# Expert outputs summed row by row through DRAM in place of a combining stage

## The chip, the cores and the metric

One core of a Trainium2 chip. The metric is the time of one execution in microseconds (us) on the device, here as the median of several runs.

## What is computed

The kernel is one step of a hybrid decoder layer: mixers (gated linear attention and differential attention), then a residual addition, then a mixture of experts with its own residual addition. The change lies in the experts. Of the reference (1024 prompt tokens and 32 sample tokens, D = 1024, 32 experts of inner width 512, the two best experts of a group for each token):

```python
gates = g_gate * jax.nn.softmax(top_v, axis=-1)
eidx = g[:, None].astype(jnp.int32) * EXPERTS_PER_GROUP + top_i.astype(jnp.int32)
def run(args):                      # one block of 128 slots of one expert
    xblk, ei = args
    h = jax.nn.silu(xblk @ w1[ei]) * (xblk @ w3[ei])
    return h @ w2[ei]
yb = lax.map(run, (xb, blk_expert)).reshape(cap, d)
contrib = yb[dest] * gate_s[:, None].astype(yb.dtype)
return jnp.zeros((n, d), yb.dtype).at[tok_s].add(contrib)
...
hp = hp + hier_moe(rms_norm(hp, norm2[l]), ...)
hs = hs + hier_moe(rms_norm(hs, norm2[l]), ...)
```

1056 tokens with two experts each are 2112 rows, 66 for an expert on the mean. An expert's rows fill the first slots of its block of 128.

## The kernel before

The program runs its stages one after the other: `project` (line 429), `mixers` (1012), `merge_and_route` (1782), `experts` (2227), `combine` (2601). Every float32 product is made of three products of a high and a low part (`products`, line 2266), so weights and rows are split first: ScalarE writes the high part (`high13` 2306, `high2` 2312), VectorE subtracts it from the whole to get the low part (`low13` 2309, `low2` 2315, `low_rows` 2318, `low_hidden` 2321).

In `project`, GpSimd fills the blocks of 16 spare experts in the DRAM tensor `ys_d` with zeros (617). `merge_and_route` leaves the residual rows h in SBUF (`k.h`, which lies in `cat`), stores the normed rows to the DRAM tensor `xn_d`, and ends with a routing block (2151): VectorE finds the slot of each token's two assignments, TensorE turns that into `order` (the token of each slot of each block), and VectorE computes `slots` and `gates`.

`experts` has one round for each expert. In round e TensorE makes the up and gate products of expert e (48 matmuls), turns the rows of expert e + 1 (`turn_rows`, 2276), makes the down products of expert e - 1 (24 matmuls) and turns the hidden of expert e (`turn_hidden`, 2288). Beside it VectorE goes through `split2` (four `low2` for the down weights), `split13` (eight `low13` for the next expert), `times_up` (2327), `low_rows` and `low_hidden`; ScalarE makes the high parts, the silu, the casts of turned rows and hidden, and copies the output of the down products to `e_y` (`keep_y`, 2330). SP loads the weights (`load13`, `load2`) into single buffers as soon as their last reader is through, and stores `e_y` to `ys_d`. GpSimd waits until the rows of an expert are turned, copies the next column of `order` to `e_row` (2387), and gathers the next rows into `e_x` (2390), a single buffer. No scheduler is at work: each engine runs its list in the order written, and semaphores tie the lists.

`combine` gathers, for each tile of 128 tokens, the two rows of `ys_d` that belong to each token (GpSimd, 2619), adds them to h with their gates (VectorE, 2628 and 2631) and stores the tile (SP, 2639 and 2641).

Of the kernel before, what the change touches and what calls it, by code (L numbers as in the profile page):

```python
# [37 lines left out]
SPARE = 16  # L38
EARLY = 2
# [5 lines left out]
def constant_table():  # L45
# [54 lines left out]
    put("token", ids)  # L100
# [328 lines left out]
def project(nc, k, io):  # L429
# [36 lines left out]
    with ExitStack() as ctx:  # L466
# [14 lines left out]
        zeros = k.cat[:, KD, W:D]  # L481

# [40 lines left out]
        s_zero, s_spare, s_back = sem("p_zero"), sem("p_spare"), sem("p_back")  # L523
# [3 lines left out]
        with nc.Block() as block:  # L527
# [84 lines left out]
            def _(pool):  # L612
                pool.memset(zeros, 0.0).then_inc(s_zero, 1)
                pool.wait_ge(s_zero, 1)
                pool.wait_ge(s_acc, 2)
                spare = k.ys[EXPERTS * BLOCK:(EXPERTS + SPARE) * BLOCK].rearrange("(p b) (j n) -> p (b j) n", p=P, n=W)
                pool.dma_start(spare, zeros.unsqueeze(1).to_broadcast([P, SPARE * (D // W), W])).then_inc(s_spare, 16)
# [6 lines left out]
                pool.wait_ge(s_spare, 16)  # L624
# [1083 lines left out]
class Choosing:  # L1708
# [52 lines left out]
    def places(self, t, ranks):  # L1761
# [11 lines left out]
        for i in range(t.start, t.stop):  # L1773
            for j in range(2):
                dve.tensor_scalar(self.hot[:, j, i, :], routing(k, "places"), self.shift[:, j, i:i + 1], routing(k, "token")[:, i:i + 1],
                                  ALU.is_equal, ALU.mult)
# [5 lines left out]
def merge_and_route(nc, k, io):  # L1782
# [3 lines left out]
    with ExitStack() as ctx, ExitStack() as merging:  # L1786
# [37 lines left out]
        s_ch, s_st = sem("m_ch"), [sem("m_st0"), sem("m_st1")]  # L1824
        x_rows = io["x_prompt"][0].rearrange("(i p) d -> i p d", p=P)
# [11 lines left out]
        with nc.Block() as block:  # L1837
            @block.sync
            def _(sp):
# [32 lines left out]
                sp.wait_ge(s_first, 32)  # L1872
                sp.wait_ge(s_st[0], 16 * 5)
# [263 lines left out]
        merging.close()  # L2137
        k.first_h13 = k.held.enter_context(nc.sbuf_tensor("first_h13", [P, 2, KD, DE], F32R, side="right"))
# [5 lines left out]
        slot_f = sb("r_slot_f", [P, 2, T])  # L2144
        spare_f, spare_e = sb("r_spare_f", [1, SPARE, E]), sb("r_spare_e", [1, SPARE])
        whose = sb("r_whose", [P, 2, T, E + SPARE], F32R)
        gsum = sb("r_gsum", [P, 2, T])
        q_cnt, q_extra, q_start, q_whose, q_ot = sem("q_cnt"), sem("q_extra"), sem("q_start"), sem("q_whose"), sem("q_ot")
        COUNT, START, SUM = 1, 2, 3

        with nc.Block() as block:
            @block.vector
            def _(dve):
# [16 lines left out]
                for j in range(2):  # L2170
# [8 lines left out]
                chain.link(dve.scalar_tensor_tensor(out=slot_f[:], in0=block_of[:], scalar=float(BLOCK), in1=shift[:], op0=ALU.mult, op1=ALU.add))  # L2179
                dve.tensor_copy(k.slots[:], slot_f[:])  # L2180
# [8 lines left out]
                dve.tensor_copy(k.order[:], k.ps[:, SUM, 0:E + SPARE])  # L2189
# [4 lines left out]
                chain.link(dve.reciprocal(k.gates[:, 0, :], gsum[:, 0]))  # L2194
                choosing.tt(k.gates[:, 1, :], k.gates[:, 0, :], best[:, 3, :], ALU.mult)
# [10 lines left out]
            def _(pe):  # L2206
# [8 lines left out]
                for j in range(2):  # L2215
                    pe.wait_ge(q_whose, j + 1)
                    for i in range(T):
                        n = rows_of(i)
                        mm = pe.matmul(k.ps[:, SUM, 0:E + SPARE], hot[0:n, j, i, :], whose[0:n, j, i, :], start=j + i == 0,
                                       stop=j == 1 and i == T - 1)  # L2220
                mm.then_inc(q_ot, 1)

# [4 lines left out]
def experts(nc, k, io):  # L2227
# [4 lines left out]
    with ExitStack() as ctx:  # L2232
# [6 lines left out]
        w2 = sb("e_w2", [P, HB, D])  # L2239
        h2, l2 = sb("e_h2", [P, HB, D], F32R), sb("e_l2", [P, HB, D], F32R)  # L2240
        row = sb("e_row", [P, 1], U32)
        x = sb("e_x", [P, D])
# [3 lines left out]
        y = sb("e_y", [P, D])  # L2246
        s_w13, s_w2 = [sem("e_w13_0"), sem("e_w13_1")], sem("e_w2_")
        s_row, s_go, s_gp, s_x = sem("e_row_"), sem("e_go"), sem("e_gp"), sem("e_x_")
# [77 lines left out]
        def times_up(dve):  # L2326
            return dve.tensor_tensor(hid[:], hid[:], k.ps[:, 3, :], ALU.mult)
# [403 lines left out]
```

## Time and profile before

| what | value |
|---|---|
| median of 3 runs | 1903.62 us (1902.86 to 1907.18) |
| span of the profiled execution | 1898.6 us, 37282 instructions |
| TensorE busy | 1635.4 us (86% of the span) |
| VectorE busy | 1292.4 us (68%) |
| ScalarE busy | 855.2 us (45%) |
| GpSimd busy | 383.0 us (20%) |
| DMA | 585.89 MB, mean 309 GB/s |

The span runs from the first to the last instruction that the profile holds; the runs are timed from outside, and their median is 5.0 us longer than the span of the profiled execution. Shares are means over stages with different limits: the projection, the mixers, the merging and routing up to some 1245 us, the experts up to some 1851 us, and the combining to the end. In the rows below PE is TensorE, PEld its weight loads, DVE VectorE, ACT ScalarE, POOL GpSimd, and SPq and POOLq the DMA queues of SP and GpSimd.

### The profile page before, as it was taken

What the parts mean: (1) busy time and instruction counts of PE and PEld (TensorE: products, weight loads), DVE (VectorE), ACT (ScalarE), POOL (GpSimd) and SP (SyncE); (2) the same over time, 40 slices, a digit from 0 to 9 for tenths busy, and PEclk for the clock granted to TensorE, in tenths of its full rate; (3) what the DMA queues carried; (4) which work ended last, traced back from release to release, by engine and by line L of the source; (5) the groups of instructions that cost most, each with busy time, mean ns of one, the idle gap of its engine ahead of it and who ended that gap; (6) DMA issues with size and microseconds to landing.
All of it is one profiled execution on the core that took longest, in us unless ns stands there. A gap on an engine that the chain in (4) does not pass through costs nothing. (4 is left out here: it accounts for less than half of the span.)

```text
span 1898.6 us, 37282 instructions
## 1 busy us (share of the span) xinstructions
PE 1635.4 (86%) x15058; PEld 1277.9 (67%) x15058; DVE 1292.4 (68%) x1743; ACT 855.2 (45%) x1358; POOL 383.0 (20%) x353
## 2 busy tenths in 40 slices
PE   6879899999478889688889699659999999999990
PEld 3647676788357777456656488448888888888870
DVE  6447342044668787679885555678898898898854
ACT  5341302132122323243434554337878787787750
POOL 0002122200213333223333000001121112221203
PEclk8989999999568999899999899869999999999995
DMA  9539599713878999999999624069999999999947
GB/s 339 186 112 359 220 347 375 292 50 127 303 263 336 383 352 419 384 344 365 379 369 382 247 89 157 28 240 358 400 410 410 403 410 405 410 409 406 407 183 285
DMA packets 108656, 585.89 MB, mean 309 GB/s; under 512 B 14673, under 2 KB 20081, under 8 KB 55537
## 3 DMA queue, kind: packets, MB, share of 16 engines
q0 software_dynamic: 46608, 304.43, 42.0%
q1 hardware_dynamic: 61920, 279.59, 37.5%
q8 instruction: 101, 1.65, 0.3%
q14 instruction: 27, 0.21, 0.0%
HBM read 538.00 MB, written 45.97 MB: 308 GB/s over the span
## 5 line engine op out<-in xcount | busy, mean ns | idle before, releaser
L2309 DVE TENSOR_TENSOR e_l<-first_w,first_h 128x1024 fp32r<-128x1024 f32 x256 | 294.7, 1218 | 9.7 <-ACT first_h L2306 7.4
L2306 ACT CAST first_h<-first_w 128x1024 fp32r<-128x1024 f32 x248 | 242.9, 1053 | 43.0 <-DMA first_w<-in_w_gate 28.2
L2268 PE MATMUL ps<-first_h,e_xh 128*128 128x512 f32 x512 | 205.4, 401 | 3.6 <-DVE e_xl L2318 3.6
L2269 PE MATMUL ps<-e_l,e_xh 128*128 128x512 f32 x512 | 203.0, 396 | 0.0
L2270 PE MATMUL ps<-first_h,e_xl 128*128 128x512 f32 x512 | 200.9, 392 | 0.0
L644 PE MATMUL ps<-wh,xh 128*128 128x512 f32 (+1 forms) x432 | 183.8, 426 | 6.2 <-DVE wl L879 6.2
L2387 POOL COPY e_row<-order 128x1 uint32 x32 | 81.0, 2530 | 513.8 <-PE ps L2276 417.3
L645 PE MATMUL ps<-wl,xh 128*128 128x512 f32 (+1 forms) x432 | 174.8, 405 | 0.0
L646 PE MATMUL ps<-wh,xl 128*128 128x512 f32 (+1 forms) x432 | 174.6, 404 | 0.0
L2315 DVE TENSOR_TENSOR e_l<-e_w,e_h 128x1024 fp32r<-128x1024 f32 x128 | 148.2, 1220 | 8.1 <-ACT e_h L2312 8.1
L387 DVE STREAM_TRANSPOSE first_w<-first_w 128x2048 f32<-128x2048 f32 x53 | 121.4, 2298 | 6.5 <-DMA first_w<-in_cache_k,rows 6.3
L2312 ACT CAST e_h<-e_w 128x1024 fp32r<-128x1024 f32 x128 | 125.0, 1061 | 0.0
L2268 PEld LDWEIGHTS ps<-first_h,e_xh 128*128 128x128 f32 x512 | 97.4, 190 | 25.8 <-DVE e_xl L2318 2.8
L2270 PEld LDWEIGHTS ps<-first_h,e_xl 128*128 128x128 f32 x512 | 96.9, 189 | 22.0
L2269 PEld LDWEIGHTS ps<-e_l,e_xh 128*128 128x128 f32 x512 | 97.4, 190 | 19.0
L2268 PE MATMUL ps<-e_h,e_hh 128*128 128x512 f32 x256 | 105.0, 410 | 3.4 <-DVE e_l L2315 3.4
L644 PEld LDWEIGHTS ps<-wh,xh 128*128 128x128 f32 (+1 forms) x432 | 80.3, 186 | 39.5 <-issue 15.5
L387 DVE STREAM_TRANSPOSE d_ring<-d_ring 128x2048 f32<-128x2048 f32 x43 | 98.6, 2299 | 10.6 <-DMA d_ring<-in_cache_k,rows 10.4
L2270 PE MATMUL ps<-e_h,e_hl 128*128 128x512 f32 x256 | 102.5, 400 | 0.0
L2269 PE MATMUL ps<-e_l,e_hh 128*128 128x512 f32 x256 | 102.4, 400 | 0.0
L646 PEld LDWEIGHTS ps<-wh,xl 128*128 128x128 f32 (+1 forms) x432 | 80.1, 185 | 24.0 <-issue 2.7
L262 PE MATMUL ps<-first_w,d_qb 128*32 128x128 f32 x1696 | 65.8, 305 | 35.0 <-DVE first_w L387 34.0
(363 smaller groups left out, 3203.6 us busy)
## 6 DMA issues: line engine op xcount, KB each, us to landing
e_w<-in_w_down SPq DMA_DIRECT2D x32, 2048.0 KB, 9.0
first_w<-in_w_up SPq DMA_DIRECT2D x62, 1024.0 KB, 7.9
first_w<-in_w_gate SPq DMA_DIRECT2D x62, 1024.0 KB, 10.9
cat<-in_w_in SPq DMA_DIRECT2D x8, 2048.0 KB, 13.0
ys_d<-e_y SPq DMA_DIRECT2D x32, 512.0 KB, 10.1
ys_d<-cat POOLq DMA_DIRECT2D x1, 8192.0 KB, 32.6
kT<-in_x_prompt SPq DMA_DIRECT2D x8, 512.0 KB, 8.2
first_w<-in_w_out SPq DMA_DIRECT2D x4, 1024.0 KB, 10.5
```

The lines of the kernel that those rows point to most:

```text
L387: dve.transpose(self.in_ring((KEYS, b, g)), self.in_ring((KEYS, b, g))).then_inc(self.s_kt, 1)
L644: pe.matmul(out, xh[:, kk, cols_], wh[:, kk, :], start=kk == 0, stop=False)
L645: pe.matmul(out, xh[:, kk, cols_], wl[:, kk, :], start=False, stop=False)
L646: return pe.matmul(out, xl[:, kk, cols_], wh[:, kk, :], start=False, stop=kk == KD - 1)
L2268: pe.matmul(out, high, w_high, start=first, stop=False)
L2269: pe.matmul(out, high, w_low, start=False, stop=False)
L2270: return pe.matmul(out, low, w_high, start=False, stop=last)
L2306: return act.copy(h13[:, :, kk, :], w13[:, :, kk, :])
L2309: return dve.tensor_tensor(l13[:, :, kk, :], w13[:, :, kk, :], h13[:, :, kk, :].bitcast(F32), ALU.subtract)
L2312: return act.copy(h2[:, j, :], w2[:, j, :])
L2315: return dve.tensor_tensor(l2[:, j, :], w2[:, j, :], h2[:, j, :].bitcast(F32), ALU.subtract)
L2387: pool.tensor_copy(row[:], k.order[:, bass.ds(e, 1)]).then_inc(s_row, 1)
```

## The change

`combine`, `ys_d`, its zero fill and `keep_y` go. The residual rows are stored to a DRAM tensor `sums_d` while they are made. In each round the residual rows of the block's tokens are gathered from `sums_d` into `acc`; VectorE adds them to the output of the down products (`add_y`), which have the gate already, since `times_up` now multiplies by it; and GpSimd stores the result by three indirect stores. A token's first expert sends its row back to `sums_d`, its second one sends it to `y_prompt` or `y_sample`. Which of the three takes a row is in `order`, which has four columns now: the row to gather, and the row in each of the three targets, or 4096 where the row isn't meant, which the bounds check leaves out. The result stands in two tiles `y` in turn. The routing block makes the gate of each slot and the four columns, and starts the gather and the load of the down weights for the first expert.

```diff
 def store(i):
+    sp.wait_ge(s_h, i + 1)
+    sp.dma_start(dram_rows(k.sums, i), k.h[0:rows_of(i), ORDER[i], :]).then_inc(s_start, 16)
     sp.wait_ge(s_xn, i + 1)
     sp.dma_start(dram_rows(k.xn, i), xn[0:rows_of(i), i % 2, :]).then_inc(s_st[i % 2], 16)
...
-                    dve.tensor_tensor(whose[:, j], routing(k, "blocks").unsqueeze(1).to_broadcast([P, T, E + SPARE]),
-                                      block_of[:, j].unsqueeze(2).to_broadcast([P, T, E + SPARE]), ALU.is_equal).then_inc(q_whose, 1)
+                    choosing.tt(whose[:, j], routing(k, "blocks").unsqueeze(1).to_broadcast([P, T, B]),
+                                block_of[:, j].unsqueeze(2).to_broadcast([P, T, B]), ALU.is_equal)
+                    dve.tensor_tensor(token_of[:, j], whose[:, j].bitcast(F32), routing(k, "token1").unsqueeze(2).to_broadcast([P, T, B]),
+                                      ALU.mult).then_inc(q_whose, 1)
...
+                for j in range(2):
+                    choosing.tt(later[:, j], block_of[:, j], block_of[:, 1 - j], ALU.is_gt)
+                    dve.tensor_tensor(gate_of[:, j, :, 2], whose[:, j].bitcast(F32), later[:, j].unsqueeze(2).to_broadcast([P, T, B]), ALU.mult)
+                    for n, part in enumerate((gate_h, gate_l)):
+                        ins = dve.tensor_tensor(gate_of[:, j, :, n], whose[:, j].bitcast(F32),
+                                                part[:, j].bitcast(F32).unsqueeze(2).to_broadcast([P, T, B]), ALU.mult)
+                    ins.then_inc(q_gate, 1)
...
+                pool.indirect_dma_start(out=k.x, out_offset=None, in_=k.xn,
+                                        in_offset=bass.IndirectOffsetOnAxis(ap=k.x_row[:], axis=0),
+                                        bounds_check=TOKENS - 1, oob_is_err=False).then_inc(k.s_x, 16)
...
-        def times_up(dve):
-            return dve.tensor_tensor(hid[:], hid[:], k.ps[:, 3, :], ALU.mult)
-
-        def keep_y(act):
-            return act.copy(y[:], k.ps[:, 5:7, :].rearrange("p b n -> p (b n)"))
+        def times_up(dve, e):
+            gate = k.gate[:, e:e + 1] if isinstance(e, int) else k.gate[:, bass.ds(e, 1)]
+            return dve.scalar_tensor_tensor(out=hid[:], in0=hid[:], scalar=gate, in1=k.ps[:, 3, :], op0=ALU.mult, op1=ALU.mult)
+
+        def add_y(dve, b):
+            return dve.tensor_tensor(y[b], k.ps[:, 5:7, :].rearrange("p b n -> p (b n)"), acc[:], ALU.add)
...
+        def scatter_sums(pool, b, landed):
+            pool.indirect_dma_start(out=k.sums, out_offset=bass.IndirectOffsetOnAxis(ap=y_row[b][:, 0:1], axis=0), in_=y[b], in_offset=None,
+                                    bounds_check=TOKENS - 1, oob_is_err=False).then_inc(landed, 16)
...
+                def pass_on(p, b):
+                    if not isinstance(p, int) or p >= 2:
+                        pool.wait_ge(s_out, p * 32 - 32)
+                        pool.sem_inc(s_free, 1)
+                    last = isinstance(p, int) and p == E - 1
+                    pool.wait_ge(s_acc, p * 16 + 16)
+                    if not last:
+                        pool.tensor_copy(s_at[:], order_of(p + 1, 0, 1))
+                    pool.tensor_copy(y_row[b][:], order_of(p, 1, 4)).then_inc(s_y_row, 1)
+                    pool.wait_ge(s_y_row, p + 2)
+                    pool.wait_ge(s_yk, p + 2)
+                    pool.sem_inc(s_gp, 1)
+                    scatter_sums(pool, b, s_sum)
+                    if not last:
+                        pool.wait_ge(s_sum, p * 16 + 16)
+                        pool.sem_inc(s_gp, 1)
+                        gather_sums(pool, s_acc)
+                    scatter_prompt(pool, b, s_out)
+                    scatter_sample(pool, b, s_out)
...
+                    for b in range(2):
+                        fetch_x(n * 2 + (6 + b))
+                        pass_on(n * 2 + (3 + b), 1 - b)
...
-                def round_(e, p):
+                def round_(e, p, done=None, b=0):
                     if p is not None:
                         split2(p)
+                    if done is not None:
+                        output(done, b)
                     if not is_last(e):
                         split13(e, 0)
                         split13(e, 1)
...
+                def output(p, b):
+                    dve.wait_ge(s_use2, p * HB + 2 * HB)
+                    dve.wait_ge(s_acc, p * 16 + 16)
+                    dve.wait_ge(s_free, p + 1)
+                    add_y(dve, b).then_inc(s_yk, 1)
...
                 for kk in range(KD):
                     dve.wait_ge(s_hi, kk + 1)
                     low13(dve, kk).then_inc(s_lo, 1)
-                dve.wait_ge(s_xh, 1)
-                low_rows(dve).then_inc(s_xl, 1)
-                rounds_of(dve, round_)
+                    if kk == 1:
+                        dve.wait_ge(s_xh, 1)
+                        low_rows(dve).then_inc(s_xl, 1)
```

`output(done)` in round e is for the expert before the one whose down weights that round splits: done = e - 2. The gathers (`gather_rows`, line 2386 of the changed kernel, and `gather_sums`, 2390) and the three stores (`scatter_sums` 2394, `scatter_prompt` 2398, `scatter_sample` 2402) are indirect DMAs of 128 rows with a bounds check.

On VectorE, in the middle of a round, from the last `low2` to the first `low13`, before:

```order
L2315 TENSOR_TENSOR e_l<-e_w,e_h 128x1024
L2468 ISA
L2309 TENSOR_TENSOR e_l<-first_w,first_h 128x2x512
L2468 REGISTER_ALU
L2309 TENSOR_TENSOR e_l<-first_w,first_h 128x2x512
```

and with the change (`cat` holds the down weights, `acc` and the two tiles `y` now, and `ps` is PSUM):

```order
L2367 TENSOR_TENSOR e_l<-cat,e_h 128x1024
L2590 ISA
L2591 ISA
L2383 TENSOR_TENSOR cat<-ps,cat 128x1024
L2565 ISA
L2361 TENSOR_TENSOR e_l<-first_w,first_h 128x2x512
L2565 REGISTER_ALU
```

The addition of the output, with its waits for the down products, the gathered residual and a free tile, stands ahead of all eight `low13` of the round.

On GpSimd, in the loop over the experts, before (`e_row` takes a column of `order`):

```order
L2387 ISA
L2387 COPY e_row<-order 128x1
L2390 DMA e_x<-xn_d,e_row 128x1024
L2385 REGISTER_ALU
L2385 COMPARE_AND_BRANCH
```

and with the change, for one expert (`cat` is the tile of rows at 2386, `acc` at 2390, and `y` as a source):

```order
L2456 COPY x_row<-order 128x1
L2386 DMA cat<-xn_d,x_row 128x1024
...
L2468 COPY e_s_row<-order 128x1
L2469 ISA
L2469 COPY e_y_row<-order 128x3
L2470 REGISTER_ALU
L2394 DMA sums_d<-cat,e_y_row 1056x1024
L2390 DMA cat<-sums_d,e_s_row 128x1024
L2398 DMA out_y_prompt<-cat,e_y_row 1024x1024
L2402 DMA out_y_sample<-cat,e_y_row 32x1024
```

One copy and one gather a round have become three copies, two gathers and three stores, and the gather of the rows for a later expert (2386, of the next turn of the loop) stands behind all of them.

## Rows read from the trace of the kernel before

**Rows 1.** Busy us by stretch (PE, PEld, DVE, ACT, POOL), clock, DMA share, GB/s.
```profile
1100.00:1200.00 100.00, 95.36 (x505) 80.59 (x504) 52.62 (x102) 46.81 (x73) 2.16 (x4) 0.97 0.31 116
1500.00:1600.00 100.00, 100.00 (x469) 82.97 (x468) 90.85 (x85) 80.71 (x90) 18.15 (x11) 1.00 1.01 408
```

**Rows 2.** Waits, 1300 to 1800 us: total us, times, longest.
```profile
POOL e_row L2387 <- PE ps L2276: 378.6, 28, 15.9
...
ACT first_h L2306 <- DMA first_w<-in_w_gate: 26.9, 23, 2.3
```

**Rows 3.** Timeline of one round: start, us, instruction, [idle before it and releaser].
```profile
1498.86 4.63 DVE L2315 TENSOR_TENSOR e_l<-e_w,e_h 128x1024 fp32r<-128x1024 f32 x4 [0.25 <-ACT e_h L2312]
...
1503.41 9.17 DVE L2309 TENSOR_TENSOR e_l<-first_w,first_h 128x1024 fp32r<-128x1024 f32 x8
...
1507.68 1.06 PE L2276 MATMUL ps<-ident,e_x 128*128 128x128 f32 x8
...
1508.91 3.72 POOL L2387 COPY e_row<-order 128x1 uint32 x1 [14.97 <-PE ps L2276]
...
1512.50 0.68 DVE L2327 TENSOR_TENSOR e_hid<-e_hid,ps 128x512 f32<-128x512 f32 x1
...
1513.10 1.22 DVE L2318 TENSOR_TENSOR e_xl<-ps,e_xh 128x1024 fp32r<-128x1024 f32 x1
...
1513.94 0.68 PEld L2288 LDWEIGHTS ps<-ident,e_hid 128*128 128x128 f32 x4
...
1514.38 1.01 ACT L2330 COPY e_y<-ps 128x1024 f32<-128x1024 f32 x1 [2.29 <-PE ps L2270]
...
1514.57 0.48 PE L2268 MATMUL ps<-first_h,e_xh 128*128 128x512 f32 x1
...
1515.29 0.59 ACT L2456 CAST e_hh<-ps 128x512 fp32r<-128x512 f32 x1
...
1515.91 0.69 DVE L2321 TENSOR_TENSOR e_hl<-ps,e_hh 128x512 fp32r<-128x512 f32 x1 [1.59 <-ACT e_hh L2456]
...
1516.86 4.63 DVE L2315 TENSOR_TENSOR e_l<-e_w,e_h 128x1024 fp32r<-128x1024 f32 x4 [0.25 <-ACT e_h L2312]
```

**Rows 4.** Timeline of the end.
```profile
1839.17 0.69 DVE L2321 TENSOR_TENSOR e_hl<-ps,e_hh 128x512 fp32r<-128x512 f32 x1 [5.80 <-ACT e_hh L2456]
...
1850.14 1.01 ACT L2330 COPY e_y<-ps 128x1024 f32<-128x1024 f32 x1 [7.22 <-PE ps L2270]
1851.24 0.34 SPq L2361 DMA_DIRECT2D ys_d<-e_y  x1
1856.74 0.94 POOL L2619 DMA_INDIRECT c_y<-ys_d,slots  x1 [54.18 <-PEq L2611]
1857.98 0.94 POOL L2619 DMA_INDIRECT c_y<-ys_d,slots  x1 [0.30 <-issue]
...
1896.29 0.34 SPq L2639 DMA_DIRECT2D out_y_sample<-cat  x1
```

**Rows 5.** Waits, 28 to 80 us, beside the zero fill.
```profile
ACT st L810 <- DMA v_d<-st: 3.4, 1, 3.4
```

**Rows 6.** Timeline from the routing block's end to the first expert.
```profile
1239.76 0.61 DVE L2176 TENSOR_TENSOR r_whose<-r_consts,r_block_of 128x432 fp32r<-128x432 f32 x1
...
1242.76 0.21 DVE L2189 CAST order<-ps 128x48 uint32<-128x48 f32 x1
...
1247.87 1.16 POOL L2390 DMA_INDIRECT e_x<-xn_d,e_row  x1 [0.81 <-POOL e_row L2387]
...
1255.21 1.97 PE L2276 MATMUL ps<-ident,e_x 128*128 128x128 f32 x8 [12.48 <-DMA e_x<-xn_d,e_row]
...
1257.35 0.18 POOL L2387 COPY e_row<-order 128x1 uint32 x1 [8.31 <-PE ps L2276]
...
1259.54 0.79 PE L2268 MATMUL ps<-first_h,e_xh 128*128 128x512 f32 x1 [2.36 <-DVE e_xl L2318]
```

**Rows 7.** DMAs into the combining's tile `c_y`, 18 gathers.
```profile
DMA to landing us min/median/max: 4.5/6.3/8.9
```

**Rows 8.** DMAs into the experts' tile `e_x`, 1300 to 1800 us, 27 gathers.
```profile
DMA to landing us min/median/max: 8.6/9.2/10.2
```

More of the change, by code:

```diff
@@ L99, in constant_table @@
     ids = np.stack([NS + P * (i - 1) + t if i else t for i in ORDER], 1)
-    put("token", ids)
+    put("token1", ids + 1)
     put("places", row * np.arange(BLOCK)[None])
@@ L2188, in _ @@
                 dve.wait_ge(q_ot, 1)
-                dve.tensor_copy(k.order[:], k.ps[:, SUM, 0:E + SPARE])
+                found = k.ps[:, SUM, 0:B]
+                chain.link(dve.tensor_scalar(beyond[:], found, 0.5, float(BEYOND), ALU.is_lt, ALU.mult))
+                dve.scalar_tensor_tensor(out=k.order[:, :, 0], in0=found, scalar=-1.0, in1=beyond[:], op0=ALU.add,
+                                         op1=ALU.add).then_inc(q_order, 1)
+                chain.link(dve.scalar_tensor_tensor(out=base[:], in0=found, scalar=-1.0, in1=beyond[:], op0=ALU.add, op1=ALU.add))
                 dve.wait_ge(q_ex, 2)
@@ new lines, in _ @@
+                dve.wait_ge(q_gs, 1)
+                chain.link(dve.tensor_copy(k.gate[:], k.ps[:, GATE, 0:B]))
+                choosing.tt(k.gate[:], k.gate[:], k.ps[:, GATE, B:2 * B], ALU.add)
+                chain.link(dve.tensor_scalar(final[:], k.ps[:, GATE, 2 * B:3 * B], float(BEYOND), None, ALU.mult))
+                choosing.tt(k.order[:, :, 1], base[:], final[:], ALU.add)
+                chain.link(dve.tensor_scalar(final[:], final[:], -1.0, float(BEYOND), ALU.mult, ALU.add))
+                chain.link(dve.tensor_scalar(near[:, 0], base[:], NS - 0.5, float(BEYOND), ALU.is_lt, ALU.mult))
@@ new lines, in _ @@
+                chain.link(dve.scalar_tensor_tensor(out=near[:, 1], in0=base[:], scalar=-float(NS), in1=near[:, 0], op0=ALU.add, op1=ALU.add))
+                choosing.tt(k.order[:, :, 2], near[:, 1], final[:], ALU.add)
+                choosing.tt(k.order[:, :, 3], base[:], final[:], ALU.add)
+            @block.sync
+            def _(sp):
+                sp.dma_start(k.w2, io["w_down"][0, 0].rearrange("(p j) n -> p j n", j=DE // P)).then_inc(k.s_w2, 16)
+            @block.gpsimd
+            def _(pool):
+                pool.memset(k.x, 0.0)
+                pool.memset(k.acc, 0.0).then_inc(q_zero, 1)
+                pool.wait_ge(q_zero, 1)
+                pool.wait_ge(q_order, 1)
+                pool.tensor_copy(k.x_row[:], k.order[:, 0, 0:1]).then_inc(q_row, 1)
+                pool.wait_ge(q_row, 1)
+                pool.indirect_dma_start(out=k.x, out_offset=None, in_=k.xn,
+                                        in_offset=bass.IndirectOffsetOnAxis(ap=k.x_row[:], axis=0),
+                                        bounds_check=TOKENS - 1, oob_is_err=False).then_inc(k.s_x, 16)
@@ L2218, in _ @@
                         n = rows_of(i)
-                        mm = pe.matmul(k.ps[:, SUM, 0:E + SPARE], hot[0:n, j, i, :], whose[0:n, j, i, :], start=j + i == 0,
+                        mm = pe.matmul(k.ps[:, SUM, 0:B], hot[0:n, j, i, :], token_of[0:n, j, i, :], start=j + i == 0,
                                        stop=j == 1 and i == T - 1)
                 mm.then_inc(q_ot, 1)
+                for j in range(2):
+                    pe.wait_ge(q_gate, j + 1)
+                    for i in range(T):
+                        n = rows_of(i)
+                        mm = pe.matmul(k.ps[:, GATE, 0:3 * B], hot[0:n, j, i, :], gate_of[0:n, j, i].rearrange("p a b -> p (a b)"),
+                                       start=j + i == 0, stop=j == 1 and i == T - 1)
+                mm.then_inc(q_gs, 1)
 def experts(nc, k, io):
@@ L2461, in _ @@
                 split2(E)
-                output(E)
             @block.vector
```

208 lines of the change are left out of this document (98 added, 110 removed).

## The prediction

> **What bounds the kernel now.** I read the busy time by stretch first, then the waits, then one round of the experts as a timeline, and last the two ends of that stage. In the expert rounds TensorE is busy for 100 us of each 100 at a granted clock of 1.00, and the 16 DMA engines are busy too (share 1.01, 408 GB/s) [rows 1]. The reader is to see two resources with nothing left and a third, VectorE, at 91%. One round lasts 1516.86 - 1498.86 = 18.00 us [rows 3]; its weights, three times 2 MiB, are 6.29 MB, and a gather and a store of 128 rows of 4 KB add 1.05: 7.34 MB, which is 408 GB/s over 18.00 us. ScalarE waits for a weight load in 23 of some 28 rounds, 26.9 us in all [rows 2], and VectorE does not notice. GpSimd is idle until TensorE has turned the old rows, 378.6 us in 28 waits [rows 2].
>
> Inside the round the edge is the hand-over at its end [rows 3]. VectorE ends the gated product at 1513.18, and TensorE fetches it at 1513.94; VectorE ends the low part of the rows at 1514.32, and the next up products start at 1514.57. So VectorE's chain has 0.76 us and 0.25 us to spare at these two places, and 1.59 us of waiting behind them, ahead of the low part of the hidden. After the last round the combining takes from the last store's issue at 1851.24 to the end of the span, 1898.6 [rows 4].
>
> The profiled execution has a span of 1898.6 us; the median of the runs, 1903.62, is 5.0 above it. I make the sum on the span and add 5.0.
>
> **Part by part.** *Zero fill gone.* It shares the early DMA time; the one wait of that stretch which it can have caused is 3.4 us of ScalarE for a store [rows 5]. Between 0 and -3.4 I take -1, since the loads beside it fill the queues anyway.
>
> *Nine residual stores in the merging.* The DMA share is 0.31 there and TensorE is busy for 95 us of 100 [rows 1]: 0. If that cover were gone, it would be 4.3 MB at 408 GB/s, +11.
>
> *Routing.* VectorE gets two token products and six gate products, each as wide as the 0.61 us one [rows 6], some 16 small operations of 0.2, and a wait for 18 more matmuls: about 9.8 us by these. But the gather for expert 0 no longer waits for the block's end. It was issued at 1247.87 and used at 1255.21, 7.3 us later; now it follows the order, ready at about 1244.2 (1242.97 and two products), by a copy and 0.8: issued at 1245.5, beside the gate work, and landed by 1253. The low part of the rows stands behind two weight parts in place of eight (2.4 us in place of 9.2). The block ends near 1255.5; turning to 1257.7, ScalarE's cast to 1258.7, the low part to 1259.9, and the first up product, at 1259.54 before, starts within 0.4 us of where it was. I take 0, with -3 to +5 for the gate chain's waits, whose rows do not exist yet.
>
> *VectorE in the rounds.* The addition of y reads PSUM and SBUF at 128x1024, as the low part of the rows does: 1.22 us [rows 3]. The gate in the product replaces an operation of the same shape: 0. ScalarE loses its copy of y, 1.01 us, which stood ahead of its cast of the hidden at 1515.29; that cast can follow the turning at about 1514.9, so the low part of the hidden and the next round's first split start some 0.4 earlier. Net, VectorE's chain comes 1.22 - 0.40 = 0.8 us later: product ready at 1514.0 (needed 1513.94), low rows at 1515.1 (needed 1514.57). TensorE loses about 0.55 us. Having lost it, it is late itself, and in the next round VectorE is in time; the loss returns every other round. That is 0.27 us a round, 30 rounds: **+8**, between 0 (the relief is larger) and +18 (a loss of 0.6 in each).
>
> *DMA and queues.* SP loses its store and its waits for the output: the weight loads can only come sooner. A round moves 6.29 MB and, with 66 valid rows (2112 assignments over 32 experts), three times 66 rows: normed rows in, residual in, sum out (each sum goes to one of the three places). That is 7.10 MB for 7.34: 0 by bytes.
>
> *GpSimd's chain.* This is the new serial path: scatter of the sums, its landing, gather of the next residual, the two output stores, index copy, next gather of rows. Call L the time from issue to landing. Let S be the start of a round's first split. The addition ends at S + 5.8 and the scatter is issued; it lands at S + 5.9 + L. Three issues of about 1.44 (1.16 [rows 6] and 0.30 between two [rows 4]), the copy and 0.8 put the gather of the rows at S + 11.2 + L, and it lands at S + 11.2 + 2L. Rows gathered in one round are turned in the next, 9.2 us ahead of the start of the round after it (1507.68 to 1516.86 [rows 3]), so two rounds hold 20.4 + 2L: a round is at least 10.2 + L. The sums go round by themselves: addition, scatter, gather, addition is 1.4 + 2L. At 18.27 us both hold if L is at most 8.0. The rows bound L by 4.5, the least of the combining's gathers on idle engines [rows 7], and by 9.2, the median of full gathers in these rounds [rows 8]. Half the rows are left out, so I take the middle, 6.9: the chain fits, and costs 0.
>
> The copy of indices matters here. One issued inside VectorE's run of splits took 3.72 us and ended with that run; one outside it took 0.18 [rows 3, 6]. With L = 6.9 the copy falls at S + 17.1, in the gap between the splits, which ends at S + 18. The Trainium skill ("SBUF — State Buffer", Who interferes with whom) says that a VectorE instruction with two SBUF inputs contends with a GpSimd instruction that reads SBUF. The trace agrees in the 3.72 us; by the rule the addition, with one of its inputs in PSUM, would open a second gap.
>
> *End.* The low hidden ends at 1839.86 [rows 4]. The addition for expert 30 then ends at 1841.1, its scatter takes 5 and the last gather 5, so expert 31's addition ends at 1852.4, where the copy of y ended at 1851.15. Three issues end at 1855, the last lands 5 later, and closing takes 2.9, about half of the 5.5 us between the last store's issue and the combining's first gather [rows 4]: 1862.8 in place of 1898.6, **-36** (landings of 3 to 9.2: -39 to -24).
>
> Sum: -1 + 0 + 0 + 8 - 36 = -29, so 1869.6 on the span, about **1875** as a median. Its own range, by the bounds of VectorE's loss, routing and end, is 1862 to 1888.
>
> **The rivals.** *First, the other side: L stays at 9.2.* If a transfer of 66 valid rows takes as long as one of 128, GpSimd's chain decides. The point is L = 8.0. At 9.2 a round is 19.4 by the rows, 19.8 by the sums. That takes the place of VectorE's loss: 1875 - 8 + 29 x 1.4 = 1908, and 1919 with 1.8; a copy that misses its gap adds up to 4.6 to its round. Taken: 1910 (1895 to 1940). For it: the 9.2 is a median under full DMA engines, which stay full, and a landing takes its slowest part's time. Against it: fewer rows, and slack shortens L as soon as rounds stretch.
>
> *Second, half of the engines are full.* The valid rows stand in the low slots. If slots 0 to 63 belong to 8 of the 16 engines, those carry 0.393 MB of weights and three times 8 rows, 0.491 MB, where each had 0.459 before. At 408/16 = 25.5 GB/s that is 19.3 us (19.0 with 22 rows): 1875 - 8 + 29 x 1.0 to 1.3 = 1896 to 1905. It decides from 16 rows on. The Trainium skill ("DMA: Bandwidth & Descriptors", The descriptor swizzle) gives such a rule for a transfer to 128 partitions: partitions 0 to 63 on engines 0 to 7. No row here shows which engine a row takes; by the rule L would not fall either, since an engine keeps its 8 rows, which speaks for the first rival too.
>
> *Third, VectorE becomes the bound.* If ScalarE's relief does not come, each round loses 0.6 to 0.85: +18 to +25, 1885 to 1892. Against it: the 1.59 us of waiting.
>
> *Fourth, it does not do what it says:* rows out of range move all the same. Five transfers of 128 rows are 2.62 MB, with the weights 8.91 MB, at 408 GB/s 21.8 us: +3.8 x 29, about 1977. Nothing in the trace excludes it.
>
> **Chances.** Forecast 0.38, first rival 0.37, second 0.10, third 0.07, fourth 0.06, something faster still 0.02. A measurement of this kernel tells about 0.2% (3.8 us) from no change. The forecast and the third are faster, as are 0.01 of the first, 0.03 of the second: with the 0.02, 0.50. Within 0.2% fall 0.07 (0.01, 0.03 and 0.03 of the first three). Slower: 0.33, 0.04 and 0.06, 0.43. The range for 8 in 10 goes from the forecast's low end, 1860, to 1930, which leaves out the fourth rival and the long end of the first.
>
> **What would show it.** Right: rounds of 18.0 to 18.6 us, TensorE's wait in them at the low rows, landings of rows, residual and sums under 8 us, GpSimd waiting for TensorE's turning, the span ending some 10 us behind the last addition. Wrong: TensorE waiting for the gather of rows, or VectorE's addition waiting for the gathered residual (first rival, landings of 8 or more); ScalarE's waits for weights beyond 1.3 us a round (second); VectorE over 97% busy (third); 8.9 MB a round (fourth). The forecast is wrong if rounds exceed 18.8 us: 30 x 0.6 more takes away half of what the end gives.

## The result

The changed kernel takes 1959.62 us in the median (1952.35 to 1965.42, 4 runs) beside 1903.24 for the kernel before: ratio 1.0298, 95% interval 1.0267 to 1.0329. Forecast was 1875, with a range of 1860 to 1930: it went the other way, and beyond the range. The profiled execution has a span of 1950.5 us, 51.9 more than before.

The busy times by stretch answer to [rows 1]: TensorE is busy for 88 to 94 us of 100, where it was for 100, and the DMA engines move 331 to 351 GB/s where they moved 408. No engine is full any more.

```profile
1500.00:1600.00 100.00, 94.26 (x421) 75.58 (x420) 86.13 (x80) 67.50 (x75) 33.63 (x38) 0.98 0.95 351
1600.00:1700.00 100.00, 88.31 (x391) 71.38 (x390) 82.33 (x76) 60.59 (x68) 33.99 (x37) 0.95 0.89 331
```

The granted clock, 1.00 before, is 0.98 and 0.95 here. Between 1350 and 1850 us it stood at the lower of its two levels (1.2 GHz) for 44 us in all, each time during or right behind a wait of TensorE for gathered rows. The 44 products that began there followed each other at 0.43 us, where it is 0.23 otherwise: some 9 us in 24 rounds, an estimate. No run separates this from the waits that it follows.

The waits from 1350 to 1850 us say who waits for whom now. GpSimd, which waited for TensorE [rows 2], waits for the landing of the stored sums and then of the gathered residual; TensorE waits for the rows that GpSimd gathers late, and VectorE's addition for the residual:

```profile
POOL cat L2390 <- DMA sums_d<-cat,e_y_row: 176.4, 24, 10.8
...
POOL e_s_row L2468 <- DMA cat<-sums_d,e_s_row: 64.0, 24, 3.7
...
PE ps L2328 <- DMA cat<-xn_d,x_row: 44.0, 11, 5.7
...
DVE cat L2383 <- DMA cat<-sums_d,e_s_row: 22.5, 15, 3.7
```

One round on GpSimd and VectorE, where [rows 3] has one copy of an index:

```profile
1499.11 1.23 DVE L2383 TENSOR_TENSOR cat<-ps,cat 128x1024 f32<-128x1024 f32 x1 [1.23 <-DMA cat<-sums_d,e_s_row]
...
1501.19 1.16 POOL L2394 DMA_INDIRECT sums_d<-cat,e_y_row  x1 [1.61 <-DVE cat L2383]
1510.42 1.04 POOL L2390 DMA_INDIRECT cat<-sums_d,e_s_row  x1 [8.07 <-DMA sums_d<-cat,e_y_row]
1511.77 1.00 POOL L2398 DMA_INDIRECT out_y_prompt<-cat,e_y_row  x1 [0.31 <-issue]
1513.08 0.97 POOL L2402 DMA_INDIRECT out_y_sample<-cat,e_y_row  x1 [0.30 <-issue]
...
1516.02 1.13 POOL L2386 DMA_INDIRECT cat<-xn_d,x_row  x1 [0.88 <-POOL x_row L2456]
...
1519.49 1.22 DVE L2383 TENSOR_TENSOR cat<-ps,cat 128x1024 f32<-128x1024 f32 x1 [0.98 <-DMA cat<-sums_d,e_s_row]
```

Read from addition to addition: 2.08 us to the scatter, 9.23 until it has landed and the next gather goes out, 9.07 until the residual is there: 20.4 us, the whole round. The landings behind this, from the DMA issues (the last number is the median from issue to landing, in us):

```profile
cat<-xn_d,x_row POOLq DMA_INDIRECT x32, 8.9
cat<-sums_d,e_s_row POOLq DMA_INDIRECT x32, 9.2
sums_d<-cat,e_y_row POOLq DMA_INDIRECT x32, 7.3
```

The 9.2 of [rows 8] did not shrink though only half of the rows are valid. And the two ends of the expert stage, with the start that answers to [rows 6] and the end that answers to [rows 4]:

```profile
1260.23 0.80 PE L2320 MATMUL ps<-first_h,e_xh 128*128 128x512 f32 x1 [2.36 <-DVE e_xl L2370]
...
1925.70 0.69 DVE L2373 TENSOR_TENSOR e_hl<-ps,e_hh 128x512 fp32r<-128x512 f32 x1 [5.33 <-ACT e_hh L2554]
1927.11 1.23 DVE L2383 TENSOR_TENSOR cat<-ps,cat 128x1024 f32<-128x1024 f32 x1 [0.71 <-DMA cat<-sums_d,e_s_row]
...
1929.19 1.13 POOL L2394 DMA_INDIRECT sums_d<-cat,e_y_row  x1 [1.80 <-DVE cat L2383]
1932.66 1.12 POOL L2390 DMA_INDIRECT cat<-sums_d,e_s_row  x1 [2.35 <-DMA sums_d<-cat,e_y_row]
...
1937.04 1.22 DVE L2383 TENSOR_TENSOR cat<-ps,cat 128x1024 f32<-128x1024 f32 x1 [4.18 <-DMA cat<-sums_d,e_s_row]
```

The first product is 0.69 us later than before. From the last low hidden's end, 1926.39, to the end of the span are 24.1 us, where it was 58.7: -34.6. Between the two lie 666.2 us, where it was 580.3: +85.8. The sum is the 51.9.

So the loss lies in the rounds: 80.2 us in the 29 from expert 1 to expert 30, and 5.8 in the round of expert 0, where the first gated product follows the first up product by 22.2 us in place of 16.4. There VectorE comes to the weight parts of expert 0 behind the longer routing block, so that the buffers come free and the next load goes out 12.0 us later. Before:

```profile
1245.79 9.17 DVE L2309 TENSOR_TENSOR e_l<-first_w,first_h 128x1024 fp32r<-128x1024 f32 x8 [1.86 <-POOLq L2380]
1250.52 0.33 SPq L2350 DMA_DIRECT2D first_w<-in_w_up  x1
```

and with the change, where ScalarE waits for that load:

```profile
1256.05 2.36 DVE L2361 TENSOR_TENSOR e_l<-first_w,first_h 128x1024 fp32r<-128x1024 f32 x2 [2.06 <-POOLq L2443]
...
1262.56 0.35 SPq L2423 DMA_DIRECT2D first_w<-in_w_up  x1
...
1270.59 3.89 ACT L2358 CAST first_h<-first_w 128x1024 fp32r<-128x1024 f32 x4 [11.67 <-DMA first_w<-in_w_gate]
```

### The profile page after: what moved, and what is told of

The parts are those of the page before. It is cut to its first block and busy times, and to the rows that moved or that the text cites. A ratio compares the mean times of both kernels' runs of the same rounds, so it can differ in the third digit from the quotient of the medians.

```text
span 1950.5 us, 37631 instructions
## 1 busy us (share of the span) xinstructions
PE 1670.6 (86%) x15076; PEld 1296.0 (66%) x15076; DVE 1314.8 (67%) x1778; ACT 826.3 (42%) x1326; POOL 475.5 (24%) x527
## 2 busy tenths in 40 slices
DMA packets 118017, 561.32 MB, mean 288 GB/s; under 512 B 30049, under 2 KB 35457, under 8 KB 64897
## 3 DMA queue, kind: packets, MB, share of 16 engines
HBM read 546.13 MB, written 71.14 MB: 316 GB/s over the span
## 5 line engine op out<-in xcount | busy, mean ns | idle before, releaser
L2367 DVE TENSOR_TENSOR e_l<-cat,e_h 128x1024 fp32r<-128x1024 f32 x128 | 148.3, 1220 | 8.0 <-ACT e_h L2364 8.0
L2364 ACT CAST e_h<-cat 128x1024 fp32r<-128x1024 f32 x128 | 124.6, 1050 | 0.0
L2321 PEld LDWEIGHTS ps<-e_l,e_xh 128*128 128x128 f32 x512 | 97.2, 190 | 22.2
L637 PEld LDWEIGHTS ps<-wh,xh 128*128 128x128 f32 (+1 forms) x432 | 80.2, 186 | 39.6 <-issue 16.0
L2390 POOL DMA_INDIRECT cat<-sums_d,e_s_row x32 | 40.3, 1259 | 223.6 <-DMA sums_d<-cat,e_y_row 222.8
## 6 DMA issues: line engine op xcount, KB each, us to landing
cat<-in_w_in SPq DMA_DIRECT2D x8, 2048.0 KB, 11.2
```

What stands on the lines that cost most here:

```text
L637: pe.matmul(out, xh[:, kk, cols_], wh[:, kk, :], start=kk == 0, stop=False)
L2321: pe.matmul(out, high, w_low, start=False, stop=False)
L2364: return act.copy(h2[:, j, :], w2[:, j, :])
L2367: return dve.tensor_tensor(l2[:, j, :], w2[:, j, :], h2[:, j, :].bitcast(F32), ALU.subtract)
```

## The experiments

For each run the round is given as the mean from the gated product of expert 1 to that of expert 30 (29 rounds) on VectorE. Before it is 18.13 us (1293.01 to 1818.69), in the changed kernel 20.89 (1299.66 to 1905.52). All ratios are against the kernel before.

| run | what | round, us | median, us | ratio (95%) |
|---|---|---|---|---|
| changed | | 20.89 | 1959.62 | 1.0298 (1.0267 to 1.0329) |
| e1 | valid rows spread over the slots | 20.01 | 1923.76 | 1.0094 (1.0059 to 1.0128) |
| e2 | all 128 rows gathered | 21.06 | 1959.98 | 1.0302 (1.0265 to 1.0339) |
| e3 | rows gathered ahead of the stores | 20.17 | 1930.15 | 1.0126 (1.0103 to 1.0148) |
| e4 | e3, and no wait for the sums | 19.37 | 1908.57 | 1.0018 (1.0002 to 1.0033) |
| e5 | e4 and e1 | 18.52 | 1882.36 | 0.9880 (0.9864 to 0.9897) |
| e6 | e3 and e1 | 19.73 | 1925.19 | 1.0089 (1.0062 to 1.0116) |
| e7 | e6, experts by groups, no wait for the last sums | 18.52 | 1887.92 | 0.9907 (0.9890 to 0.9923) |
| e8 | transfers of slots 0 to 63 | 19.86 | 1923.95 | 1.0101 (1.0084 to 1.0118) |
| e9 | a quarter of the weights loaded | 18.51 | 1879.46 | 0.9868 (0.9848 to 0.9888) |
| e10 | e7 with a thin addition | 18.26 | 1873.91 | 0.9848 (0.9827 to 0.9869) |
| e11 | weights in runs of 4 KB | 19.88 | 1923.91 | 1.0101 (1.0082 to 1.0121) |
| e12 | e7 with the addition moved | 18.23 | 1875.72 | 0.9852 (0.9830 to 0.9875) |

### e1: where the valid rows stand

```diff
-    put("places", row * np.arange(BLOCK)[None])
+    r = np.arange(BLOCK)
+    bit = lambda n: r >> n & 1
+    slot = bit(0) << 6 | bit(3) << 5 | bit(1) << 4 | bit(2) << 3 | bit(3) << 2 | bit(0) << 1 | bit(1)
+    slot ^= bit(4) << 5 | bit(5) << 1 | bit(6)
+    put("places", row * np.argsort(slot)[None])
```

> The slot of a row is permuted (one constant): the first 64 rows of an expert stand in 64 slots spread over the 128, 4 in each aligned group of 8, in place of slots 0 to 63. Same rows, bytes, waits. Theory A (a landing lasts as long as its fullest DMA engine, and the low slots belong to half of the engines): landings of residual, sums and rows fall by about 2 us from 9.2, 7.8 and 8.9; the chain of the sums falls from 20.4 to some 16 and TensorE and VectorE decide again: rounds of 18.3 to 18.6 us, 1875 to 1895 in all. Theory B (full queues set a landing, wherever its rows stand): landings within 0.5 us, 1945 to 1970.

The landing of the rows fell as theory A has it, from 8.9 to 6.6 us, and TensorE waited for them 4 times in place of 11:

```profile
cat<-xn_d,x_row POOLq DMA_INDIRECT x32, 6.6
```
```profile
PE ps L2332 <- DMA cat<-xn_d,x_row: 17.8, 4, 5.4
```

The sums' landing stayed at 7.3, and from the issue of the residual's gather to the addition it still took 9.4 us in the median. So the round trip remained, and the time went only half of the way. The slots matter, and are not all.

### e2: how many rows move

```diff
-dve.scalar_tensor_tensor(out=k.order[:, :, 0], in0=found, scalar=-1.0, in1=beyond[:], op0=ALU.add,
-                         op1=ALU.add).then_inc(q_order, 1)
+dve.tensor_scalar(k.order[:, :, 0], found, -1.0, 0.0, ALU.add, ALU.max).then_inc(q_order, 1)
```

> Empty slots gather row 0, as in the kernel before, in place of being left out: both gathers move all 128 rows, the stores still leave rows out. Theory A: the fullest engine keeps its 8 rows a gather, landings of the gathers stay within 0.7 us, and the time within 1.5% of the changed kernel (1930 to 1990). Theory C (the number of rows sets a landing): landings of the two gathers go up by 1.5 us or more, rounds by 2 to 3 us, 2010 to 2050.

Twice the rows cost 0.4 and about 0.5 us of landing (0.6 and 1.0 in the medians between 1350 and 1800 us), and no time that could be told (1959.98 to 1959.62 us):

```profile
cat<-xn_d,x_row POOLq DMA_INDIRECT x32, 9.3
cat<-sums_d,e_s_row POOLq DMA_INDIRECT x32, 9.7
```

Theory C falls, and with it the ground on which the forecast had shortened the landing: leaving out the upper slots saves next to nothing. Whether it matters how many valid rows fall to one DMA engine is another question, on which e1 and e5 bear.

### e3 and e4: which chain

The gather of rows is issued right behind the scatter, its index copied beforehand (e3); and the sums go to a tensor of their own, so that the gather of the residual waits for no landing (e4, where each output row holds one of its two experts).

```diff
                     scatter_sums(pool, b, s_sum)
+                    if then is not None:
+                        issue_x(then, b)
                     if not last:
                         pool.wait_ge(s_sum, p * 16 + 16)
                         gather_sums(pool, s_acc)
```

> The gather of normed rows goes ahead of the wait for the sums' landing and of the two output stores (its index is copied beside the stores' indices, into two tiles in turn). If the round trip of the sums binds (addition to scatter 2.1, landing 9.2, landing 9.1: 20.4 us), TensorE's 44 us of waiting for the rows go, the wait of the addition for the residual grows in their place, and the time falls by no more than 15 us (1940 to 1960). If the chain through the rows binds, rounds fall to some 18.5 to 19.5 and the time to 1880 to 1920.

> As the one before, and the sums are scattered to a tensor of their own that nobody gathers from, so the gather of the next residual waits for no landing; each output row holds the residual and one of its two experts. Same instructions and bytes, one wait less in the chain. If the round trip of the sums binds, rounds of 18.3 to 18.8 us and 1875 to 1900, with landings as long as in the changed kernel. If the load of the DMA engines binds (half of them over-full), rounds stay at 19.0 or more, 1900 to 1930, with ScalarE's wait for weights above 1.3 us a round.

e3 gained some 29 us and so fell between its two brackets: TensorE's wait for rows is gone, the addition's wait for the residual grew from 22.5 to 41.7 us, and both chains had their part.

```profile
DVE cat L2384 <- DMA cat<-sums_d,e_s_row: 41.7, 23, 3.6
```

e4 took away the round trip and landed at 19.37 us a round, in the second bracket of its expectation, with ScalarE waiting for weights 1.8 us each of 42 times:

```profile
ACT first_h L2359 <- DMA first_w<-in_w_gate: 75.6, 42, 2.9
```

With no round trip left, this is the sign and the size that the prediction gave for its second rival (19.0 to 19.3 us), which the longer rounds had hidden. The landings, expected to be as long as in the changed kernel, grew from 8.9 to 13.4 us for the rows and from 7.3 to 11.2 for the sums:

```profile
sums_out_d<-cat,e_y_row POOLq DMA_INDIRECT x32, 11.2
...
cat<-xn_d,e_x_row POOLq DMA_INDIRECT x28, 13.4
```

### e5 and e6: the two together, and the slots with the round trip kept

> The gather that waits for no landing (sums scattered to a tensor of their own, each output row holds the residual and one of its two experts) and the permuted slots together. Alone the first gave even rounds of 19.3 us with ScalarE waiting 2.9 us a round for weights, the second 19.7. If those 19.3 us are the load of the fuller half of the DMA engines (0.485 MB a round at 25.5 GB/s is 19.0), spreading the rows takes it to 0.44 MB, 17.4 us, and TensorE and VectorE decide: 18.0 to 18.6 us, 1868 to 1890. If it is the sum of all packets, left-out rows included, or GpSimd's five issues, spreading changes nothing: 1900 to 1912.

> Permuted slots and the early gather of rows, the outputs complete. Each alone gave 19.7 and 19.9 us a round, with landings of sums and residual of 8.2 and 9.4 us in the middle in both. If the round trip of the sums is what is left (2.1 + 8.2 + 9.4 = 19.7), the two together give 19.3 to 19.8 a round and 1905 to 1922. If it was the index copies and the gather of rows, they add up: 18.3 to 18.9 and 1875 to 1895.

In e5, the permuted slots on top of e4 take ScalarE's wait for weights from 75.6 to 21.1 us and the round from 19.37 to 18.52, with more bytes a second and TensorE busy again:

```profile
ACT first_h L2363 <- DMA first_w<-in_w_gate: 21.1, 24, 1.8
```
```profile
1500.00:1600.00 100.00, 99.25 (x456) 80.99 (x455) 93.57 (x88) 71.32 (x80) 39.14 (x45) 1.00 0.98 385
```

The landings fell from the 13.4 and 11.2 us of e4 to 8.5 for the rows and 7.4 for the sums, so here the sums follow the slots too.

e6 keeps the round trip, and keeps 19.73 us; its 1925.19 lies 3 us above its bracket. Of the four kernels with an early gather (e3 to e6), each of the two causes costs some 0.4 to 0.9 us a round by slots (20.17 to 19.73, 19.37 to 18.52) and 0.8 to 1.2 by the round trip (20.17 to 19.37, 19.73 to 18.52). The Trainium skill ("DMA: Bandwidth & Descriptors", The descriptor swizzle) gives partitions 0 to 63 of a 128-partition transfer to engines 0 to 7. The times agree with it in so far as the same rows in spread slots end most of ScalarE's wait (75.6 to 21.1 us). No trace here shows which engine a row takes, and the permutation evens out several such maps at once, so it does not tell which map holds.

### e7: another order of the experts

A token's two experts are always of one group of eight. Taking experts 0, 8, 16, 24, 1, 9 and so on, four in a row share no token, so a gather need not wait for the scatter that went out just ahead of it, only for the one before. Weights, `order` and gates are indexed by the new sequence, in loops of four steps.

```diff
+        def expert(step, n=None):
+            g = step % 4 * 8 + step // 4
+            return g if n is None else n + g
...
                     scatter_sums(pool, b, s_sum)
                     if not last:
-                        pool.wait_ge(s_sum, p * 16 + 16)
                         gather_sums(pool, s_acc)
+                    if then is not None:
+                        issue_x(then, b)
+                    pool.wait_ge(s_sum, p * 16 + 16)
```

> The experts are taken group by group in turn (0, 8, 16, 24, 1, 9, ...). A token has both its experts in one group, so four experts in a row share no token, and the gather of the next residual may go out without waiting for the landing of the sums just stored (it waits for those of the round before). With the early gather of rows and the permuted slots; outputs complete. If the round trip of the sums was the loss, the same as the kernel before it with its separate tensor: 18.0 to 18.6 us a round, 1868 to 1890, faster than the kernel before. If the order of experts or the register arithmetic costs, 1890 to 1910.

The rounds are those of e5, with complete outputs, and 0.9% below the kernel before.

### e8: fewer slots

All five indirect transfers cover slots 0 to 63 (`x[0:64]`, `acc[0:64]`, `y[b][0:64]` and their indices), leaving out an expert's rows beyond the 64th.

> The changed kernel with its five indirect transfers cut to slots 0 to 63, so that rows beyond the 64th of an expert are left out: no more valid rows on any engine than with permuted slots (four), and half as many left-out rows to step over. Theory A (valid rows alone make a landing): as with permuted slots, rounds of 19.5 to 19.9 and 1915 to 1930. Theory D (a left-out row takes a turn among the weights' packets as a valid one does): the landings fall by 1.5 us or more each and the rounds to 18.3 to 18.8, 1875 to 1895.

The time is that of theory A, and the landings did not fall as theory D has it (8.8 us for the rows, 8.4 for the sums). But the run doesn't decide: the DMA share is 1.02 at 368 GB/s, where e5 had 0.98 at 385, and between 1350 and 1850 us ScalarE waits 76.2 us for weights, where it waited 23.5 in the changed kernel. The DMA engines were busier for fewer bytes, which may hide a gain.

```profile
1500.00:1600.00 100.00, 97.93 (x445) 79.19 (x444) 92.74 (x86) 72.70 (x81) 31.47 (x44) 1.00 1.02 368
```

The Trainium skill ("SBUF — State Buffer", Door 1: The DMA port swizzle) has 64 partitions from 0 on reach half of the ports. That fits; no run here separates it.

### e9 and e11: what makes a landing long

```diff
 part = slice(KD // 2 * half, KD // 2 * (half + 1))
+part = slice(part.start, part.start + 1)
...
-sp.dma_start(w2[:], one(W2, e)).then_inc(s_w2, 16)
+sp.dma_start(w2[:, 0:1], one(W2, e)[:, 0:1]).then_inc(s_w2, 16)
```

> The changed kernel with every weight load of the rounds cut to a quarter (one of four rows of each piece), so that three quarters of the weights are those of an earlier expert; all instructions, waits, index copies and indirect transfers as they are. If the landings of 8 to 9 us come from the weights' traffic, they fall to the 3.5 (sums) and 4.3 (residual) that the last rounds show without it, the round trip to some 10 us, and rounds are 18.0 to 18.7 though the low slots stay on half of the engines: 1865 to 1890. If an indirect transfer of 128 slots takes its 8 us by itself, rounds stay at 19.5 or more, 1925 to 1960.

With a quarter of the weights, and nothing else changed, the landings halve and the rounds are 18.2 and 18.6 in turn, round trip and low slots notwithstanding:

```profile
cat<-xn_d,x_row POOLq DMA_INDIRECT x32, 4.3
cat<-sums_d,e_s_row POOLq DMA_INDIRECT x32, 5.4
sums_d<-cat,e_y_row POOLq DMA_INDIRECT x32, 3.0
```

So some 4 us of each landing come of the weights' traffic, and without them the round trip fits into a round. In the round of expert 0 the first gated product follows the first up product by 16.6 us, nearly as before the change, so the loss there is the wait for the late load. e11 asks whether the size of its pieces matters:

```diff
-sp.dma_start(w13[:, 0, part], one(W1, e)[:, part]).then_inc(s_w13[half], 16)
+for a in (part.start, part.start + 2):
+    sp.dma_start(w13[:, 0, a:a + 2], one(W1, e)[:, a:a + 2]).then_inc(s_w13[half], 16)
...
+for a in (0, 1, 2, 3):
+    sp.dma_start(w2[:, a:a + 1], one(W2, e)[:, a:a + 1]).then_inc(s_w2, 16)
```

> The changed kernel with each weight load of the rounds cut into pieces whose runs are 4 KB (gate and up: 2 loads in place of 1; down: 4 in place of 1), where they were 8 and 16 KB; same bytes, outputs complete. If an indirect transfer waits for its turn behind a fixed number of the weights' packets, its landing falls by 2 us or more with their size, and rounds fall to 18.5 to 19.3: 1885 to 1925. If it waits for bytes, or for the low slots' engines, landings stay within 0.7 us and the time at 1945 to 1975.

```profile
cat<-xn_d,x_row POOLq DMA_INDIRECT x32, 8.0
cat<-sums_d,e_s_row POOLq DMA_INDIRECT x32, 8.0
sums_d<-cat,e_y_row POOLq DMA_INDIRECT x32, 7.7
```

Between the two: the gathers land some 1 us sooner, the sums do not, and the round is 1.0 us shorter. Piece size is part of a gather's landing and no more. What a shorter landing is worth the run does not tell, as another limit takes over: TensorE's wait for rows falls from 44.0 to 2.0 us, but ScalarE's wait for weights rises from 23.5 to 102.1:

```profile
ACT first_h L2359 <- DMA first_w<-in_w_gate: 102.1, 46, 4.4
```

### e10 and e12: VectorE's share

e7's rounds last 18.1 and 18.7 us in turn, the loss every other round that the prediction had worked out, and TensorE waits for the low rows in 12 rounds of 27. From the start of one round's split to that of the next 1531.58 - 1512.89 = 18.69:

```profile
1509.54 0.73 DVE L2385 SCALAR_TENSOR_TENSOR e_hid<-e_hid,gate,ps 128x512 f32<-128x512 f32 x1
...
1512.89 4.63 DVE L2372 TENSOR_TENSOR e_l<-cat,e_h 128x1024 fp32r<-128x1024 f32 x4 [0.26 <-ACT e_h L2369]
...
1527.66 0.74 DVE L2385 SCALAR_TENSOR_TENSOR e_hid<-e_hid,gate,ps 128x512 f32<-128x512 f32 x1
...
1531.58 4.63 DVE L2372 TENSOR_TENSOR e_l<-cat,e_h 128x1024 fp32r<-128x1024 f32 x4 [0.26 <-ACT e_h L2369]
```

```diff
-return dve.tensor_tensor(y[b], k.ps[:, 5:7, :].rearrange("p b n -> p (b n)"), acc[:], ALU.add)
+return dve.tensor_tensor(y[b][:, 0:64], k.ps[:, 5, 0:64], acc[:, 0:64], ALU.add)
```

> The kernel with the experts by groups in turn, with VectorE's addition cut to 64 of 1024 columns, so that the rest of each output row is left out of it. That kernel's rounds go 18.1, 18.7, 18.1, 18.7. If the 1.22 us of the addition make TensorE late every other round, the 18.7 go, rounds are 18.0 to 18.1 and the time falls by 9 to 13 us to 1872 to 1880. If something else does (the deeper register arithmetic, DMA), 1884 to 1892.

Rounds of 18.1 to 18.3, but for one of 18.7 near the end: the addition was it, at 0.26 us a round in the mean (18.52 to 18.26). e12 keeps the whole addition and moves it:

```diff
                     if p is not None:
                         split2(p)
-                    if done is not None:
-                        output(done, b)
...
                         low_rows(dve).then_inc(s_xl, 1)
+                    if done is not None:
+                        output(done, b)
                     dve.wait_ge(s_hh, e + 1)
                     low_hidden(dve).then_inc(s_hl, 1)
```

> The kernel with the experts by groups in turn, with the addition moved on VectorE from ahead of the eight parts of the next weights to between the low part of the rows and that of the hidden, where VectorE waits for ScalarE (0.8 us a round in that kernel); outputs complete. There it adds the expert whose down products have just ended. If the addition's place makes TensorE late every other round, the 18.7 go: rounds of 18.0 to 18.2 us and 1870 to 1882. If VectorE's sum of work decides, wherever the addition stands, or the down products are not done by then, rounds stay at 18.4 or more, 1884 to 1895.

TensorE is busy for 100 us of 100 again and rounds are 1537.05 - 1518.88 = 18.17 us. The addition waits 0.9 us a round for the down products, where VectorE had waited for ScalarE:

```profile
1500.00:1600.00 100.00, 100.00 (x463) 81.99 (x462) 94.95 (x89) 72.74 (x82) 54.28 (x48) 1.00 1.00 393
```
```profile
1518.88 0.74 DVE L2385 SCALAR_TENSOR_TENSOR e_hid<-e_hid,gate,ps 128x512 f32<-128x512 f32 x1
...
1537.05 0.73 DVE L2385 SCALAR_TENSOR_TENSOR e_hid<-e_hid,gate,ps 128x512 f32<-128x512 f32 x1
```
```profile
DVE cat L2388 <- PE ps L2327: 25.6, 28, 4.2
```

It is the fastest version with complete outputs: 1875.72 us, 1.5% below the kernel before and 4.3% below the changed kernel.

## Why the prediction was wrong

The step that failed is GpSimd's chain, put at 0 for a landing of L = 6.9 us. The reason given was that half of the rows are left out, so that L lies between the 9.2 of full gathers and the 4.5 on idle engines. Measured were 9.2 for the residual, 8.9 for the rows and 7.3 for the sums. e2 shows that leaving out the upper slots shortens a landing by 0.4 to 1.0 us and no more, and e9 that the weights' traffic makes some 4 us of it. That traffic was still there, at 331 to 351 GB/s in place of 408; the longer rounds did not shorten the landings, as the prediction had it in its argument against the first rival. e1 shows that the place of the rows is a part. The nearest row, the 9.2 under the same loads, was the one to take.

The formula was nearly right. 1.4 + 2L had the scatter 1.3 us behind the addition's start, and it is 2.1; with the medians between issues, 8.2 and 9.4, the round trip is 19.7 us, and the round was 20.9. The rest goes with the gather of the rows behind the stores, which held TensorE up by 44.0 us in 24 rounds. e3 took that wait away, and its round is 0.7 us shorter; the round trip remained. The first rival, given 0.37, had the mechanism and the side; its 1910 (1895 to 1940) was too low, since it let one chain decide, and two took turns. The copy of the index, for which it allowed up to 4.6 us a round, took 1.1 us at most.

Point by point:

- *Zero fill, -1:* the 3.4 us wait is gone, but the product that opens the rounds is 0.7 us later in the end. That product comes between 1256.00 (e4) and 1266.23 us (e6) in kernels that are the same up to there but for a constant, so a term of this size can't be told.
- *Residual stores in the merging, 0:* TensorE is busy for 95.37 us of the same 100, with the DMA share at 0.44. Right.
- *Routing, 0:* +0.69 at the first product, by all that lies ahead of it, which by the same spread can't be told from 0. What the sum left out is the 5.8 us behind it in the round of expert 0: the prediction had the weight loads come only sooner, and the first one went out 12.0 us later.
- *VectorE, +8:* mechanism right, as e7 shows, where the round trip is gone; in the changed kernel it lies hidden. By e10 the addition costs 0.26 us a round, where 0.27 were forecast. The whole of e7's round is 0.39 longer than before (18.52 to 18.13), 11 us in 29; the rest, which e12 has too (18.23), isn't explained.
- *End, -36:* -34.6.
- *GpSimd, 0:* the +80.2 us of the 29 rounds less VectorE's 8 to 11, some +70.
- *Second rival (half of the engines full):* that low slots cost time holds, as e4 and e5 show, but behind the round trip, so it could not be seen in the changed kernel's waits for weights; that it is half of the engines is not shown.
- *Third rival (VectorE the bound):* not reached; VectorE is busy for 82 to 86 us of 100.
- *Fourth rival (left-out rows move):* false. 341 GB/s, the mean of the two stretches, times 20.89 us are 7.1 MB a round, as forecast; and e2, which gathers the rows left out, moves 577.55 MB in all in place of 561.32.

The other half of the lesson is that a gain of the size forecast was there to be had: e12 takes 1875.72 us with the round trip gone, the gather of rows ahead of the stores, the rows spread and the addition where VectorE had waited. That this is the forecast's 1875 is luck: e12 pays less for the addition than the sum had, and some 5.7 us in the round of expert 0 that the sum did not have.

Left open is how a landing of 9 us divides into waiting for a turn and moving, why the sums' landing did not follow the slots in e1 as it did from e4 to e5, and what part the lower clock has in the changed kernel's rounds.

## What to carry to other kernels

A result that goes out to DRAM and comes back within a round costs two landings in series, and a landing is to be taken from a row under the traffic that will be there; leaving out the rows of the upper slots hardly shortened it here. Ask first whether the data really must come back: an order of the work in which neighbours share nothing takes the wait away. Where a block is part empty, spread the full rows over the partitions (19.37 to 18.52 us a round here); and put an operation that must be added where its engine waits already.

## What was not expected of the hardware

Rows that the bounds check leaves out still show as packets, though their bytes don't move. The page's line on packets has 30049 under 512 bytes, 14673 before; of the 15376 more, 14144 are as many as the rows left out (1984 in each of the two gathers, 10176 in the three stores). In e2, which gathers those 2 x 1984 rows, the small packets are 3969 fewer and the bytes 16.2 MB more. The changed kernel and e2:

```profile
DMA packets 118017, 561.32 MB, mean 288 GB/s; under 512 B 30049, under 2 KB 35457, under 8 KB 64897
```
```profile
DMA packets 118016, 577.55 MB, mean 295 GB/s; under 512 B 26080, under 2 KB 31488, under 8 KB 64896
```

The page's bytes written to HBM rose from 45.97 to 71.14 MB. That is what comes out if all 128 rows of each of the 96 indirect stores count (+50.3 MB), with the residual (+4.3) and without the old stores (-16.8), zeros (-8.4) and outputs (-4.3). In e8, whose stores cover 64 slots, it is 45.97: half of the 50.3 less. So that line counts rows that never moved, and the packets' sum does not.
